# Encoder block on eight cores: the products behind the last attention step use all PSUM banks, and their convolution taps read PSUM

**Profiler page.** One profiled execution on the slowest core, in us unless ns is written; L12 is line 12 of the kernel. 1 busy time (PEld: TensorE's weight loads), 2 busy tenths in 40 slices (PEclk: granted clock), 3 DMA queues, 4 the chain that ended last, 5 costly groups with the idle time before them and its releaser, 6 DMA issues.

```text
span 2855.6 us, 64204 instructions; the slowest of 8 cores (2841.3 to 2855.6 us)
## 1 busy us (share of the span) xinstructions
PE 2488.5 (87%) x19582; PEld 1588.6 (56%) x19582; DVE 1898.4 (66%) x3374; ACT 1875.8 (66%) x2792; POOL 827.9 (29%) x822
## 2 busy tenths in 40 slices
PE   5997889988898899898988988998988998988865
PEld 2443555555565565565655655665655665665544
DVE  3553555557658758758757767767757768758675
ACT  3433555667767778768767768768867868767432
POOL 1333333321223133133133133133133133133332
PEclk9998999999999999999999999999999999999989
DMA  6324443453344344345344344354344354354464
GB/s 155 103 75 76 90 84 76 88 143 102 92 138 140 96 145 135 97 141 141 97 141 138 90 151 136 94 156 134 99 152 130 93 158 134 99 156 144 127 204 138
DMA packets 212310, 348.97 MB, mean 122 GB/s; under 512 B 39792, under 2 KB 105328, under 8 KB 210928
## 3 DMA queue, kind: packets, MB, share of 16 engines
q1 hardware_dynamic: 208816, 319.17, 38.2%
q0 software_dynamic: 3168, 25.69, 5.5%
HBM read 324.33 MB, written 61.34 MB: 135 GB/s over the span
## 4 chain that ended last, share of the span: by engine, by line
PE 46%; DVE 26%; issue 14%; ACT 5%; DMA 4%; POOL 1%; DVEq 1%; SPq 0%; ACTq 0%; POOLq 0%
PE PS L856 9%; PE PS L844 9%; PE PS L913 8%; PE PS L925 6%; PE PS L887 4%; DVE g L1301 4%; DVE u L1301 3%; DVE at L1338 3%; PE PS L900 3%; DVE u L1299 2%; PE PS L799 2%; ACT pT L1095 2%; PE PS L801 2%; DVE fb L1378 2%; PE PS L795 2%
## 5 line engine op out<-in xcount | busy, mean ns | idle before, releaser
L1095 ACT ACTIVATE pT<-PS,tab 128x768 bf16<-128x768 f32 (+1 forms) x1280 | 1105.4, 878 | 244.6 <-PE PS L844 145.1
L913 PE MATMUL PS<-h,w 128*128 128x386 bf16 (+1 forms) x3872 | 770.2, 327 | 60.2 <-DVE fb L1281 22.5
L844 PE MATMUL PS<-qz,kT 128*128 128x384 bf16 (+1 forms) x2816 | 685.1, 325 | 147.0 <-ACT pT L1095 99.0
L856 PE MATMUL PS<-vt,pT 128*128 128x129 bf16 x8192 | 686.0, 222 | 22.4 <-DVE acc L1198 10.3
L856 PEld LDWEIGHTS PS<-vt,pT 128*128 128x128 bf16 x8192 | 576.9, 99 | 211.2 <-issue 44.1
L913 PEld LDWEIGHTS PS<-h,w 128*128 128x128 bf16 x3872 | 379.9, 99 | 318.0 <-issue 95.8
L737 POOL TENSOR_TENSOR u<-g,u 128x384 f32<-128x384 f32 (+1 forms) x242 | 262.0, 1083 | 775.4 <-DVE u L1303 775.4
L925 PE MATMUL PS<-at,wd 128*128 128x384 bf16 (+1 forms) x1936 | 389.4, 328 | 35.9 <-ACT rg L1025 17.0
L844 PEld LDWEIGHTS PS<-qz,kT 128*128 128x128 bf16 x2816 | 217.7, 99 | 203.3 <-issue 188.6
L1301 DVE SCALAR_TENSOR_TENSOR g<-rg,par,g 128x384 f32<-128x384 f32 (+1 forms) x242 | 177.6, 734 | 209.2 <-ACT g L1036 208.7
L925 PEld LDWEIGHTS PS<-at,wd 128*128 128x128 bf16 x1936 | 190.0, 99 | 165.0 <-issue 59.6
(11 more groups left out here) (110 smaller groups left out, 2739.7 us busy)
## 6 DMA issues: line engine op xcount, KB each, us to landing
w<-wup_s SPq DMA_DIRECT2D x484, 256.0 KB, 2.8
wd<-wdn_s SPq DMA_DIRECT2D x176, 352.0 KB, 3.5
w<-wout_s SPq DMA_DIRECT2D x88, 256.0 KB, 3.1
xr<-xT SPq DMA_DIRECT2D x80, 192.0 KB, 3.5
x_s<-mix SPq DMA_DIRECT2D x40, 384.0 KB, 4.6
xt<-xT SPq DMA_DIRECT2D x7, 2048.0 KB, 11.7
xr<-x_s SPq DMA_DIRECT2D x72, 192.0 KB, 3.3
yT<-fb SPq DMA_DIRECT2D x36, 384.0 KB, 4.5
```

What stands on the lines that cost most here:

```text
L844: ins = e.matmul(ps[2 * (DN.pos[g] % 2) + m][:, 0:n], kT[h][:, kb * 128:(kb + 1) * 128], qz[f % 4][:, m, 0:n], start=True, stop=True)
L856: ins = e.matmul(ps[4 + m][:, 129 * s:129 * (s + 1)], pT[g % NPT][:, m, s * 128:(s + 1) * 128], vt[:, kb, h, 0:129], start=(ST.first[g] an ...
L913: ins = e.matmul(o[:, 0:nn], w8[r8 % NW8][:, k, :], h2[:, k, 0:nn], start=(k == 0), stop=(k == 7))
L1095: e.activation(pT[g % NPT][:, :, 0:n], sc_pair(g, n), AF.Exp, bias=tcol(col), scale=0.125).then_inc(a_ex, 1)
```

**Starting point.**

| what | value |
|---|---|
| time, median of 3 runs | 2854.66 us (2851.92 to 2858.62) |
| the profiled execution's own time | 2857.26 us |
| its span on the slowest core (core 4) | 2855.6 us |
| spans of the cores | 2841.3 to 2855.6 us |
| PE, VectorE, ScalarE, GpSimd busy over the span | 87%, 66%, 66%, 29% |
| 2760 to 2820 us: PE busy | 11.66 + 13.76 + 13.53 us of 60 |
| 2760 to 2820 us: VectorE busy | 18.43 + 17.97 + 17.19 us of 60 |
| 2760 to 2820 us: ScalarE busy | 6.91 + 10.24 + 7.34 us of 60 |
| 2820 to 2840 us: PE busy, VectorE busy | 16.08 us, 5.05 us of 20 |

**Reference program.**

```python
def reference(x, ...):            # x (8, 4096, 1024) f32, one layer
    h = rms_norm(x, g_mix_pre)
    u = h @ w_mix_in
    y_conv = short_conv_mixer(u[..., :1536], conv_w, g_conv_out)   # B * conv3(C * h), group RMSNorm
    y_att = diff_attention(u[..., 1536:], lam, g_subln, lambda_init)   # 4 heads, two softmaxes, ALiBi
    x = x + rms_norm(concatenate([y_conv, y_att]) @ w_mix_out, g_mix_post)
    h = rms_norm(x, g_ffn_pre)
    gate, up = split(dwconv3(h @ w_up, ffn_conv_w, ffn_conv_b))    # d_ff 2816, width-3 taps over positions
    x = x + rms_norm((silu(gate) * up) @ w_down, g_ffn_post)
    return x
```

**Change tried.** The products behind the last step, `n >= tail`, go round all eight banks, in the order given by `ring`, and each waits for the product eight places before it; the first six that enter banks 0 to 5 wait until the last exponential and the last evacuation of the attention output are done. For G and U of the tail (`direct`), ScalarE no longer copies the product to SBUF: it reads the bank and writes the middle tap of either branch, with scale and bias. VectorE's outer taps read the bank instead of the copy, and its own middle tap of the up branch is dropped; the bank is then free when both taps are done. The last head's closing operations, which were placed 2 to 7 steps behind its last product, are all placed 1 step behind it.

```diff
+        ring = [6 + self.tail % 2, 7 - self.tail % 2, 0, 1, 2, 3, 4, 5]
+        self.bank = [6 + n % 2 if n < self.tail else ring[(n - self.tail) % 8] for n in range(self.n)]
+        self.prev = [n - 2 if n < self.tail + 2 else n - 8 for n in range(self.n)]
...
     def bank(n):
-        return ps[6 + n % 2]
+        return ps[DN.bank[n]]
...
+    def wait(f, steps):
+        return steps if f + 1 < 4 * NCH else 1
+
+    def direct(b, j):
+        return DN.of["G", b, j] >= DN.tail
...
-                yield ST.pv[32 * f + 31] + 7
+                yield ST.pv[32 * f + 31] + wait(f, 7)
...
                 o = bank(n)
-                if n >= 2:
...
+                u = DN.prev[n]
+                if n < 2:
+                    e.wait_ge(a_ln, 8)
+                elif n >= DN.tail + 2 and u < DN.tail:
+                    e.wait_ge(a_ex, ST.n)
+                    e.wait_ge(v_ev, len(ST.end))
...
+                elif DN.prod[u][0] in "GU":
+                    x, t, i = DN.prod[u]
+                    k = 2 * (22 * t + i) + "GU".index(x) + 1
+                    if direct(t, i):
+                        e.wait_ge(v_t2, k)
                     else:
-                        e.wait_ge(v_d, DN.dve[n - 2])
+                        e.wait_ge(a_raw, k)
...
+                        if direct(b, j):
+                            e.wait_ge(l_gu, jj - NGB + 1)
+                            e.wait_ge(v_gt, jj - NGB + 1)
+                        if direct(b, j):
+                            e.activation((g0, u0)[x][jj % NGB][:, 0:no], bank(DN.of[kind, b, j])[:, 1:1 + no], AF.Identity,
+                                         bias=pcol(P_FB + 22 * x + j), scale=pcol(P_FW + (22 * x + j) * 3 + 1)).then_inc(a_raw, 1)
+                            continue
                         e.activation((rg, ru)[x][jj % NGB][:, 0:no + 2], bank(DN.of[kind, b, j])[:, 0:no + 2], AF.Copy).then_inc(a_raw, 1)
...
                 for j in range(22):
+                    if direct(b, j):
+                        continue
                     yield due("G", b, j) + 2
...
-                        if kind == "G":
+                        if direct(b, j):
+                            r = bank(DN.of[kind, b, j])
+                            e.wait_ge(a_raw, k + 1)
+                        elif kind == "G":
                             e.wait_ge(a_mg, jj + 1)
                         else:
                             e.wait_ge(a_raw, k + 1)
```

More of the change, by code:

```diff
@@ L724, in pool_or @@
                 ns = chunk_n(f // 4) // 128
-                yield ST.pv[32 * f + 31] + 5
+                yield ST.pv[32 * f + 31] + wait(f, 5)
                 e.wait_ge(v_fs, 7 * f + 7)
@@ L863, in pe_dense @@
                 o = bank(n)
-                if n >= 2:
[L865 to L871, removed]
-                    else:
-                        e.wait_ge(v_d, DN.dve[n - 2])
+                u = DN.prev[n]
[4 more added lines that the diff above has]
+                    e.wait_ge(v_ev, len(ST.end))
+                elif DN.prod[u][0] == "H":
+                    e.wait_ge(a_h, DN.prod[u][1] + 1)
+                elif DN.prod[u][0] in "GU":
[3 more added lines that the diff above has]
+                        e.wait_ge(v_t2, k)
+                    else:
+                        e.wait_ge(a_raw, k)
+                elif DN.prod[u][0] in "123":
+                    e.wait_ge(a_nl, stat_at(*DN.prod[u]))
                 else:
-                    e.wait_ge(a_ln, 8)
+                    e.wait_ge(v_d, DN.dve[u])
                 if kind in ("H", "C", "B"):
@@ L1220, in dve_fin @@
             e.tensor_scalar(rz[:, 1, 0:ns], rz[:, 1, 0:ns], sm[:, 0:1], None, op0=ALU.mult).then_inc(v_fs, 1)
-            yield ST.pv[32 * f + 31] + 2
+            yield ST.pv[32 * f + 31] + wait(f, 2)
             e.tensor_tensor(od[:, 0:ns, :], acc[:, 0, 0:ns, 0:128], rz[:, 0, 0:ns].unsqueeze(2).broadcast_to([128, ns, 128]), op=ALU.mult).then_inc(v_fs, 1)
-            yield ST.pv[32 * f + 31] + 3
+            yield ST.pv[32 * f + 31] + wait(f, 3)
             e.wait_ge(v_fs, 7 * f + 3)
@@ L1227, in dve_fin @@
             ins.then_inc(v_fs, 1)
-            yield ST.pv[32 * f + 31] + 4
+            yield ST.pv[32 * f + 31] + wait(f, 4)
             e.wait_ge(v_fs, 7 * f + 4)
@@ L1234, in dve_fin @@
             e.tensor_scalar(oms[:, 0:ns], oms[:, 0:ns], 1.0 / 128.0, 1e-5, op0=ALU.mult, op1=ALU.add).then_inc(v_fs, 1)
-            yield ST.pv[32 * f + 31] + 6
+            yield ST.pv[32 * f + 31] + wait(f, 6)
             e.wait_ge(l_or, f + 1)
```

**After the run.** Faster: a run takes 1.2% less time than it did.

The changed kernel takes 2820.93 us against 2856.23 us before (medians of 5 runs each): a ratio of 0.9878, 95% interval 0.9862 to 0.9895, so 35 us less.

What follows compares the result with a forecast made beforehand. VectorE was taken to set the pace in the tail. Gains of 11 and 2 (dropped taps), 2 (bank reads), 2 (mixing) and 5 us (end), about 22, less 1 for waits, gave 2834 us, range 2825 to 2846.

Steps and rivals of the forecast that it cites:

- the taps that read the bank: Tail, VectorE's outer taps reading PSUM: no loss expected, 2 us of gain counted, perhaps fewer collisions with GpSimd.
- the stretch up to the first norm sum: Before the last chunk's pairs: mixing products run ahead, copies keep their place in VectorE's order, 2 us; four wider pairs, 2.
- The dropped middle tap of the up branch: Tail pairs: VectorE loses 0.41 us and a 0.1 gap per pair; 11 us over 22 pairs, about 2 for four wider.
- the loss of 1 us: Tail: waits that the last head's undivided end puts into VectorE's order, 1 us taken off the gain.
- The end: Down products: with eight banks PE stands some four pairs ahead, first eight run beside the last taps; 5 us.
- The way to slower: Three-operand taps slower from PSUM, 0.3 us each: 31 us lost, about 2863 us; slower by over 0.2% given 0.05.

**Why the time fell by more than forecast.**

VectorE set the pace of the tail, the work behind the last attention product, as the prediction said, and the change acts where it works. What the forecast got wrong were the sizes of two terms: the taps that read the bank, and the stretch up to the first norm sum. It forecast 21 us of gain, and the tail became 33 us shorter. Below, g taps and u taps are the outer taps of the gate and of the up branch.

- **The dropped middle tap of the up branch.** Forecast: 11 us for the 22 pairs of the last chunk, 2 for the four wider ones. With that operation put back on VectorE, nothing else changed, the tail grew by 11.9 us. Right within a few us: the operation that was put back took 0.54 us, as it read the bank, and the one that the change dropped 0.41.
- **The taps that read the bank: the step that failed.** The prediction counted 2 us for them in all, said that reading PSUM "may also collide less with GpSimd", and gave that no price of its own. The trace of before had it: g taps at 0.67 and 0.68 us beside u taps of the same form at 0.49. That is 22 x (0.19 + 0.18) = 8 us. With the g taps alone made to read an SBUF copy again they took 0.75 and 0.64 us and the pairs 8.6 us more. The prediction priced all taps by the u taps' 0.488 us and shows no g tap.
- The Trainium skill, "SBUF — State Buffer", section "Who interferes with whom", says that a VectorE instruction with two SBUF inputs contends with a GpSimd instruction that reads SBUF, since the second input comes through a shared read interface, and that one with at most one SBUF input does not, outside the modes that use both ports. This case's traces agree: 0.95 us from two SBUF inputs inside a GpSimd product, 0.49 from PSUM and SBUF inside one.
- **The stretch up to the first norm sum, the second term that was too small.** Forecast: 2 us for mixing products that run ahead, 2 for the dropped taps of the four wide pairs, less 1 lost because the last head's closing operations are no longer spread over the steps, 3 together. Measured: the stretch from the last attention product to the first norm sum was 9.1 us shorter (means over the cores, here as in what follows). VectorE began its eight copies of the mixing products 17.1 us behind the last attention product where it had been 22.2, so 5.1 earlier; of these 1.5 are g taps of the four wide pairs that no longer meet GpSimd (6.4 to 4.9 us busy), and some 2 the dropped taps. The copies then took 5.0 us from first start to last end instead of 8.4, 3.4 less.

  With the banks alone the stretch was 6.1 us shorter (31.7 to 25.6), with the bank-read taps alone 3.6 (to 28.1); with both, but the last head's closing operations spread as before, it was 24.0 against 22.6, so the closer placing gave about 1.4, and the loss of 1 us forecast for it did not show.

  In the trace of before the third mixing product waited 4.21 us for VectorE's first copy; from then on the copies waited for PE, 0.45 to 1.43 us each, the last ones 0.9 us apart. After, the products had run ahead and the copies followed one another. VectorE's mix copies of before and after:

```profile
2692.05 0.42 DVE L1273 COPY mix<-PS 128x256 f32<-128x256 f32 x1
...
2699.68 0.42 DVE L1273 COPY mix<-PS 128x256 f32<-128x256 f32 x1 [0.52 <-PE PS L900]
```

```profile
2681.19 0.41 DVE L1298 COPY mix<-PS 128x256 f32<-128x256 f32 x1
...
2681.99 0.75 DVE L1298 COPY mix<-PS 128x256 f32<-128x256 f32 x2
...
2684.42 1.73 DVE L1298 COPY mix<-PS 128x256 f32<-128x256 f32 x5
```

From first start to last end that is 8.05 us before and 4.96 after, on these cores. The prediction kept the copies' place in VectorE's order but did not count that they would then come without waits. Part of these waits was TensorE's clock. In the kernel before PE stood still for 4.12 us ahead of the first mixing product and for 4.21 ahead of the third, and behind the second of these waits the granted clock was 0.50 (2692.7 to 2695.0 us), the lower level, 1.2 GHz (PE, before):

```profile
2694.38 1.06 PE L900 MATMUL PS<-ycw,w 128*128 128x256 bf16 x4
...
2696.72 0.60 PE L900 MATMUL PS<-ycw,w 128*128 128x256 bf16 x4
```

Four matmuls followed the four before them after 0.85 us there, and after 0.44 at 2.4 GHz; as an estimate from these starts, 1.3 us of the copies' waits on that core. Over the cores the granted clock from the first mixing product to the norm sum was 0.74 before and 0.97 after.
- **The end.** Forecast 5 us, measured 4.6, but partly by luck. The down products started 8.5 us ahead of the last gated row, two and a half pairs and not the four that the prediction had. Banks alone give 9.3 us here. That the bank is then free after the copy can be one reason, but not the only one: with the middle tap put back on VectorE, the taps still reading the bank, the end was also shorter, 25.3 us against 28.4, and with the g taps on a copy 25.5. In these two the pairs last longer and the down products start 11.9 and 11.0 us ahead of the last gated row, so more of them run beside the pairs: some 3 us of what the shorter pairs gained was lost again in the end. How the rest divides is open. Weight loads still hold PE between the down products, before the change for 3.02 us at one of them; after it, three waits of 0.45 to 1.01 us (timeline after, PE):

```profile
2783.68 5.30 PE L941 MATMUL PS<-at,wd 128*128 128x257 bf16 x44 [0.74 <-DMA wd<-wdn_s]
2789.42 6.38 PE L941 MATMUL PS<-at,wd 128*128 128x257 bf16 x55 [0.45 <-DMA wd<-wdn_s]
2796.82 2.58 PE L941 MATMUL PS<-at,wd 128*128 128x257 bf16 x22 [1.01 <-DMA wd<-wdn_s]
```

- **The way to slower.** Three-operand taps that run slower from PSUM did not occur: 0.479 to 0.487 us against 0.488.

The main cause, outright: a gate/up pair takes 0.88 us less (19.3 us over 22 pairs), since VectorE has that much less to do, about 0.5 from the dropped tap and its gap and 0.4 from g taps that no longer meet GpSimd; and eight banks are what lets it use that. With bank-read taps on two banks the pairs took 92.6 us, with eight banks and the old taps 94.0, with both 74.1 (74.2 with both and the last head's closing operations spread as before). The prediction treated banks and taps as terms to be added; for the pairs they are factors: on two banks VectorE stood idle 18.6 us, over the 22 pairs, ahead of the first g tap of each. That this did not spoil the forecast was luck: both were in the change. The two undersized terms, 6 us at the taps that met GpSimd (8 against 2) and 6 ahead of the norm sum (9.1 against 3), make 12 of the 14 us by which the gain of 35 exceeds the 21 forecast.

**What to carry to other kernels.**

Compare the means of one operation's twins (here g and u taps of the same shape) before pricing a change: an excess in one of them can be a collision with what runs beside it, and the timeline shows with what. Here moving one input to PSUM took it away whole. When a consumer is moved onto the PSUM bank itself, the bank is held longer; count how many banks the ring PE, ScalarE, VectorE needs, or the saved work returns as idle time. Parts of a change that free an engine and parts that feed it are to be tested together as well as alone.

**What the runs showed of the hardware that I had not expected.**

- A VectorE operation with two SBUF inputs (257 columns, f32) that starts inside a GpSimd product ended 0.28 us behind it each of the three times that are shown here: 2790.85 + 0.95 against 2790.61 + 0.91 before, 2769.46 + 0.98 against 2769.43 + 0.73 and 2767.19 + 0.77 against 2766.84 + 0.84 with the g taps on the copy. It started 0.24, 0.03 and 0.35 us behind the product's start, and the end followed the product's end, not its own start. Over the eight cores of the kernel before, the median of 112 such taps is the same 0.28 us.
- One bank-read input is enough to be free of it: over 22 pairs no mean of a tap is above 0.487 us, though 167 of the g taps, over the eight cores, start inside a product.
- The same middle tap (one input, f32, 257 columns) took 0.408 us from SBUF before the change and 0.540 us from the bank, while three-operand taps cost the same from either. The Trainium skill, "VectorE: DVE Perf Modes", section "Why PSUM operands drop a tier", says that an f32 operation with an operand in PSUM loses the mode that fetches from both read ports. The middle tap's two durations agree; that the mode is the reason no run here shows.
- In one stretch of the pairs the transfers of weights took nearly all of the DMA engines' time, a share of 0.98, and PE waited for them, 7.0 us in all. Windows after, core 1 (columns: window, length, busy us and instructions of PE, weight loads, VectorE, ScalarE and GpSimd, granted clock, DMA share, GB/s):

```profile
2740.00:2760.00 20.00, 12.97 (x72) 8.48 (x70) 17.68 (x35) 7.64 (x16) 7.46 (x10) 0.66 0.98 255
2760.00:2780.00 20.00, 19.51 (x174) 16.42 (x172) 18.18 (x44) 11.84 (x26) 6.54 (x9) 1.00 0.70 203
```

The mean granted clock was 0.66 in the stretch in which PE waited for weights (1.2 GHz for part of it, 2.4 for the rest), and 1.00, 2.4 GHz throughout, in the next, in which it was busy 19.51 of 20 us. VectorE was busy 17.68 and 18.18 us in the two and waited for ScalarE once, 0.4 us, so the pairs went on at its pace. The kernel before had a like stretch, 2760 to 2780 us: a DMA share of 0.87 and a granted clock of 0.74.
